# First v unit tile by tile, last three output tiles in halves, and identity matmuls without a reader in TensorE's first pauses

### Which function is being tuned?

```python
def mixer_layer(x, ...):
    h = rms_norm(x, norm_g)
    proj = einsum('btd,de->bte', h, w_in)            # d 1024 -> e 2560
    u, g_pool, v_a, v_b, g_conv = split(proj, 5 x 512)
    pooled = (trailing-window mean of u - u) @ pool_mix * pool_scale
    pool_out = silu(g_pool) * pooled
    v = v_a * sigmoid(v_b)                           # GLU
    c = silu(layer_norm(causal_dwconv(v, 31 taps)))
    conv_out = silu(g_conv) * (c @ pw_w + pw_b)
    return x + concat(pool_out, conv_out) @ w_out, states
y = rms_norm(mixer_layer(x, ...), final_g)
```

### What does the change do?

Three parts. First, `warm(n)` puts n matmuls of the identity on itself into TensorE's program, writing columns of a PSUM bank that `utile(3)` overwrites later; nobody reads them. Second, the first v unit goes tile by tile like u (`v_tiles`, with `v_out` split off `v_unit`), its two weight blocks are cast on ScalarE, `trans(3)` goes behind `utile(2)`, and the copies of u (`uout`) go behind the end of that v unit. Third, `last_two` (tiles 14 and 15, three pieces for tile 15) becomes `last_tiles` (tiles 13, 14 and 15, two halves each): the gain is multiplied into a separate buffer before the norm's factor is known, the factor is then applied on ScalarE, or for the very last half on VectorE, and tile 15 is stored in two halves.

```diff
         def cast_win(m, eng):
             wkey[m] = 'WIN%d' % m
-            S.op(eng, lambda e: e.tensor_copy(out=WIN[:, m, :], in_=STG[m][:]), reads=['STG%d' % m],
-                 writes=['WIN%d' % m])
+            if eng == 'act':
+                act(WIN[:, m, :], STG[m][:], AF.Copy, ['STG%d' % m], ['WIN%d' % m])
+            else:
+                S.op(eng, lambda e: e.tensor_copy(out=WIN[:, m, :], in_=STG[m][:]), reads=['STG%d' % m],
+                     writes=['WIN%d' % m])
...
+            def warm(n):
+                for _ in range(n):
+                    mm(PSB_[bs[3][0]][:, 384:512], IDB[:], IDB[:], True, True, ['IDB'], [bs[3][1]])
...
+        def v_tiles(q, c):
+            bs = [psum(), psum()]
+            held.update(b for b, _ in bs)
+
+            def tile(j, ms=(0, 1)):
+                for i in ms:
+                    m = (MVB, MVA)[i] + c
+                    for k in range(8):
+                        mm(PSB_[bs[i][0]][:, j * 128:(j + 1) * 128], wk(m, k), HT[:, q, k, j * 128:(j + 1) * 128],
+                           k == 0, k == 7, [wkey[m], 'HT%d' % (4 * q + j)], [bs[i][1]])
+
+            def out():
+                held.difference_update(b for b, _ in bs)
+                v_out(q, c, bs[0], bs[1])
+            return tile, out
...
+        def last_tiles():
+            outk = []
+            pend_scale = []
+            for i, p in enumerate(range(NPH - 3, NPH)):
+                q, pq = p // 4, p % 4
+                xr, xk, sc = XR[p % 6], 'XR%d' % (p % 6), 56 + 4 * i
+                for hf in range(2):
+                    sl = slice(hf * 512, hf * 512 + 512)
+                    b, bk = psum()
...
+                        mm(PSB_[b][:], lh, WOUT[:, e_, sl], e_ == 0, e_ == 7, [lk, 'WOUT'], [bk])
+                    pk, fk, ssk = '%s_%d' % (xk, hf), 'XF%d_%d' % (i, hf), 'SSL%d' % (sc + hf)
+                    tt(xr[:, sl], PSB_[b][:], xr[:, sl], ALU.add, [bk, xk], [pk])
+                    S.op('act', lambda e, sl=sl, c=sc + hf, xr=xr: e.activation(
+                        out=JUNKB[:, sl], in_=xr[:, sl], func=AF.Square, scale=1.0 / 32.0,
+                        accum_out=STAT[:, c:c + 1]), reads=[pk, 'STAT'], writes=[ssk, 'JUNKB'])
+                    if i == 0 and hf == 0:
+                        fin_pend()
+                    tt(XF[i][:, sl], xr[:, sl], FGB[:, sl], ALU.mult, [pk, 'FGB'], [fk])
+                    if hf == 0:
+                        ts(STAT[:, sc:sc + 1], STAT[:, sc:sc + 1], EPS_RMS, ALU.add, [ssk], [ssk], eng='pool')
+                        if pend_scale:
+                            pend_scale.pop()()
+                tt(STAT[:, sc:sc + 1], STAT[:, sc:sc + 1], STAT[:, sc + 1:sc + 2], ALU.add,
+                   ['SSL%d' % sc, 'SSL%d' % (sc + 1)], ['SSL%d' % sc], eng='pool')
+                rs, rsk = STAT[:, sc + 2:sc + 3], 'RSL%d' % i
+                tt(rs, STAT[:, sc:sc + 1], NEGH[:, 0:1], ALU.pow, ['SSL%d' % sc, 'NEGH', 'STAT'], [rsk], eng='pool')
+
+                def scale(i=i, p=p, rs=rs, rsk=rsk):
+                    for hf in range(2):
+                        sl = slice(hf * 512, hf * 512 + 512)
+                        fk = 'XF%d_%d' % (i, hf)
+                        if p == NPH - 1 and hf == 1:
+                            ts(XF[i][:, sl], XF[i][:, sl], rs, ALU.mult, [fk, rsk], [fk])
+                        else:
+                            act(XF[i][:, sl], XF[i][:, sl], AF.Copy, [fk, rsk], [fk], scale=rs)
+                        if p == NPH - 1:
+                            S.op('sp' if hf else 'act', lambda e, sl=sl: e.dma_start(out=yp_d[p][:, sl], in_=XF[i][:, sl]),
+                                 reads=[fk], writes=['o_yp%d_%d' % (p, hf)], dma='stl%d' % hf)
+                    if p < NPH - 1:
+                        S.op('sp', lambda e: e.dma_start(out=yp_d[p], in_=XF[i][:]), reads=['XF%d_0' % i, 'XF%d_1' % i],
+                             writes=['o_yp%d' % p], dma='st%d' % (p % 6))
+                pend_scale.append(scale)
+            pend_scale.pop()()
...
         cast_win(9, 'dve')
+        warm(50)
         trans(0)
+        warm(16)
         pre(1)
         utile(0, (0, 1))
         cast_win(10, 'dve')
         cast_win(11, 'dve')
+        warm(38)
         trans(1)
         utile(0, (2, 3))
         utile(1)
         pre(2)
         pre(3)
+        cast_win(0, 'act')
+        warm(36)
         trans(2)
+        warm(14)
+        utile(2)
+        cast_win(4, 'act')
+        vtile, vout = v_tiles(0, 0)
         trans(3)
-        utile(2)
+        vtile(0)
+        vtile(1)
+        vtile(2)
         utile(3)
+        vtile(3)
+        vout()
         uout()
...
-        for m in (0, 4, 1, 5, 2, 6):
+        for m in (1, 5, 2, 6):
             cast_win(m, 'pool')
-        v_unit(0, 0)
         pre(4)
         pre(5)
...
-                if p == NPH - 2:
-                    last_two()
+                if p == NPH - 3:
+                    last_tiles()
                     break
```

More of the change, by code:

```diff
@@ L527, in out, with v_out @@
                     held.discard(bs[c][0])
-            return tile, out
+            return (tile, out, warm) if q == 0 else (tile, out)
         def v_unit(q, c):
             acc, bk = proj(q, MVB + c)
+            v_out(q, c, (acc, bk), None)
+        def v_out(q, c, a, a2):
+            acc, bk = a
+            if a2 is not None:
+                acc = PSB_[acc]
             t = cnt['th'] % 2
@@ L534, in v_unit @@
             act(TH[t][:], acc[:], AF.Tanh, [bk], ['TH%d' % t], scale=0.5)
-            acc2, bk2 = proj(q, MVA + c)
+            acc2, bk2 = proj(q, MVA + c) if a2 is None else (PSB_[a2[0]], a2[1])
             s = q % 2
@@ L773, in fin @@
             return rms(i, xr, xk, 2, n, JUNKB[0:n, :], 'JUNKB')
-        def last_two():
-            def part(p, i, lo, n):
+        def last_tiles():
+            outk = []
+            pend_scale = []
+            for i, p in enumerate(range(NPH - 3, NPH)):
                 q, pq = p // 4, p % 4
[L779 to L840, removed]
@@ new lines, in last_tiles @@
+                xr, xk, sc = XR[p % 6], 'XR%d' % (p % 6), 56 + 4 * i
+                for hf in range(2):
+                    sl = slice(hf * 512, hf * 512 + 512)
+                    b, bk = psum()
+                    for e_ in range(8):
+                        if e_ < 4:
+                            lh, lk = PL[:, e_, p, :], 'MIXP%d_%d' % (q, e_)
+                        else:
+                            lh, lk = MIXC[q % 2][:, e_ - 4, pq * 128:(pq + 1) * 128], 'MIXC%d_%d' % (q % 2, e_ - 4)
+                        mm(PSB_[b][:], lh, WOUT[:, e_, sl], e_ == 0, e_ == 7, [lk, 'WOUT'], [bk])
[11 more added lines that the diff above has]
+                            pend_scale.pop()()
@@ L883, in build_program @@
         JUNKB = at(0, "JUNKB", (128, 1024), BF16)[0]
-        XF = at(16384, "XF", (128, 512), F32)[0]
+        XF = [at(16384 + 4096 * i, "XF%d" % i, (128, 1024), F32)[0] for i in range(3)]
         S.op('pool', lambda e: e.memset(NEGH[:], -0.5), writes=['NEGH'])
@@ L910, in build_program @@
         gain()
-        utile, uout = u_tiles(0)
+        utile, uout, warm = u_tiles(0)
         pre(0)
@@ L1131, in build_program @@
         outs = ['o_ys', 'o_st']
-        outs += ['o_yl0', 'o_yl1'] + ['o_yp%d' % p for p in range(NPH - 1)]
+        outs += ['o_yp15_0', 'o_yp15_1'] + ['o_yp%d' % p for p in range(NPH - 1)]
         S.op('sp', None, reads=outs)
```

### What does the profiler show before the change?

The page is one execution under the profiler, slowest core; times in us unless marked ns, Lnnn a source line. Parts: engine busy times, 40 slices in busy tenths (PEclk is TensorE's granted clock), DMA queues, the critical chain, the costliest instruction groups (busy, mean ns, idle before and its releaser), DMA issues.

```text
span 282.7 us, 4651 instructions; the slowest of 8 cores (281.2 to 282.7 us)
## 1 busy us (share of the span) xinstructions
PE 257.2 (91%) x1776; PEld 142.1 (50%) x1776; DVE 179.3 (63%) x286; ACT 149.4 (53%) x263; POOL 61.9 (22%) x103
## 2 busy tenths in 40 slices
PE   4376999899899999999999899999999999999970
PEld 1276657657444454444566544545444544454440
DVE  1434164455499999999953695348664865667673
ACT  1442634988832468753299727825625634361251
POOL 0129363534502020016100002101201211121222
PEclk9997999999999999999999999999999999999996
DMA  5999999400999743529498039132434542634333
GB/s 127 323 315 339 338 276 336 137 1 2 92 198 155 185 103 103 79 77 223 72 167 151 0 65 301 24 133 89 147 134 162 215 148 92 224 125 176 148 148 148
DMA packets 22952, 44.37 MB, mean 157 GB/s; under 512 B 9649, under 2 KB 13361, under 8 KB 22802
## 3 DMA queue, kind: packets, MB, share of 16 engines
q1 hardware_dynamic: 21154, 38.90, 44.8%
q0 software_dynamic: 1488, 4.85, 11.8%
q10 hardware_dynamic: 288, 0.33, 0.3%
HBM read 38.00 MB, written 10.93 MB: 173 GB/s over the span
## 4 chain that ended last, share of the span: by engine, by line
PE 66%; ACT 14%; DVE 8%; issue 5%; POOL 4%; DMA 2%; SPq 0%; DVEq 0%; ACTq 0%
PE PS L377 60%; PE PS L381 5%; ACT WT L359 5%; ACT HG L428 3%; DVE PL L373 3%; POOL STAT L362 2%; DMA XA<-xp 2%; DVE HG L373 2%; ACT JUNKB L428 2%; ACT HT L359 2%; DVE XR L362 1%; ACT SGP L359 1%; POOL STAT L366 1%; ACT LNOT L359 1%; DVE XR L373 1%
## 5 line engine op out<-in xcount | busy, mean ns | idle before, releaser
L377 PE MATMUL PS<-HT,WIN 128*128 128x512 bf16 (+1 forms) x832 | 149.2, 338 | 4.1 <-ACT HT L359 3.1
L377 PEld LDWEIGHTS PS<-HT,WIN 128*128 128x128 bf16 x832 | 73.3, 102 | 67.9 <-ACT HT L359 4.0
L428 ACT ACTIVATE JUNKB<-XR 128x1024 bf16<-128x1024 f32 x14 | 14.8, 1058 | 47.5 <-DVE XR L362 47.5
L373 DVE SCALAR_TENSOR_TENSOR HG<-XA,STAT,GB 128x1024 bf16<-128x1024 f32 x16 | 22.0, 1373 | 25.0 <-POOL STAT L362 20.7
L366 POOL TENSOR_SCALAR STAT<-STAT 128x1 f32<-128x1 f32 (+2 forms) x32 | 11.1, 347 | 114.2 <-ACT JUNKB L428 75.2
L359 ACT ACTIVATE WT<-WTAB,PP 128x384 bf16<-128x384 f32 x64 | 33.7, 607 | 1.9 <-DMA WTAB<-wtab 1.9
L362 DVE TENSOR_TENSOR XR<-PS,XR 128x512 f32<-128x512 f32 (+1 forms) x33 | 21.8, 671 | 17.7 <-PE PS L377 17.7
L377 PE MATMUL PS<-WOUT,PL 128*128 128x512 bf16 (+1 forms) x132 | 33.0, 373 | 0.0
L377 PE MATMUL PS<-WOUT,MIXC 128*128 128x512 bf16 (+1 forms) x132 | 33.0, 373 | 0.0
L359 ACT ACTIVATE HT<-PS 128x1024 bf16<-128x1024 bf16 x16 | 16.4, 1024 | 17.7 <-PE PS L381 17.6
L373 DVE SCALAR_TENSOR_TENSOR XR<-XR,STAT,FGB 128x1024 f32<-128x1024 f32 (+1 forms) x17 | 20.1, 1185 | 6.3 <-POOL STAT L362 6.3
(11 more groups left out here) (107 smaller groups left out, 271.2 us busy)
## 6 DMA issues: line engine op xcount, KB each, us to landing
XA<-xp SPq DMA_DIRECT2D x16, 512.0 KB, 16.1
XR<-xp SPq DMA_DIRECT2D x16, 512.0 KB, 3.5
yp<-XR SPq DMA_DIRECT2D x15, 512.0 KB, 2.7
STG<-w_in SPq DMA_DIRECT2D x12, 512.0 KB, 16.6
vdram<-VST SPq DMA_DIRECT2D x4, 520.0 KB, 4.6
VS<-vdram SPq DMA_DIRECT2D x4, 520.0 KB, 6.6
WIN<-w_in POOLq DMA_DIRECT2D x2, 1024.0 KB, 15.7
WOUT<-w_out POOLq DMA_DIRECT2D x1, 2048.0 KB, 20.2
```

Of the source, the lines that this page charges most:

```text
L373: S.op('dve', lambda e: e.scalar_tensor_tensor(out=out, in0=a, scalar=s, in1=b, op0=op0, op1=op1), reads=reads, writes=writes)
L377: S.op('pe', lambda e: e.matmul(out, lhsT=lhsT, rhs=rhs, start=start, stop=stop), reads=reads, writes=writes)
L428: S.op('act', lambda e: e.activation(out=junk, in_=xt, func=AF.Square, scale=1.0 / 32.0, accum_out=ss[0:npart, :]), reads=[xk, 'STAT'], wr ...
```

### What were the times without the change?

| what | value |
|---|---|
| time, median of 3 runs (lowest, highest) | 286.11 us (285.19 to 286.24) |
| the profiled execution: its time, and its span | 284.05 us, 282.7 us |
| TensorE (PE) busy | 257.2 us, 91% of the span |
| VectorE, ScalarE, GpSimd busy | 179.3, 149.4, 61.9 us |
| DMA share of its engines in 25.0 to 26.1, 26.1 to 38.0, 38.0 to 49.5, 55.0 to 66.0 us | 1.02, 1.00, 0.98, 0.01 |
| granted TensorE clock in 11.0 to 22.5, 22.5 to 25.0, 25.0 to 26.1, 26.1 to 38.0, 38.0 to 49.5 us | 1.00, 0.94, 0.50, 0.91, 1.00 |
| TensorE idle in 66 to 120, 120 to 200, 200 to 259 us | 1.7, 1.4, 0.1 us |
| end of the last matmul | 274.2 us |
| in the last tiles: add of 512 columns; square of 512 columns with its sum; power step on GpSimd | 0.70; 0.73; 0.57 us |

### What was predicted before the run?

TensorE, never idle for long from 66 us, was taken as the bound, with the head limited by tile arrival and half speed. Head 1.2 us plus end 1.6 us gave 2.8 us less: 283.3 us, range 281.6 to 285.6 us.

### Did it help?

Change in run time: +0.45%.

The changed kernel takes 286.39 us (median of 19 runs, 285.55 to 287.26) where the kernel before takes 285.35 us (median of 19). The ratio is 1.0045, with a 95% interval of 1.0032 to 1.0058: slower by 0.45%, about 1.3 us. The ratio is taken over the fast runs, in which one run of the kernel before, of 307.04 us, has no part; the two medians themselves stand 1.0 us apart.

The account below looks back on a forecast made before the run.

Parts of the forecast that it names:

- 1.2 us at the head: Start of the kernel: tile 4's transposes start near 36.2 us instead of 37.44 us, so the head keeps about 1.2 us.
- 1.6 us at the end: End of the kernel: last factor at about 277.0 us, last stores, half as large, at 277.7 us: 1.6 us less.
- begins near 32.9 us, hardly earlier: Head, ScalarE: tile 4's square, behind the 2.07 us u copies, begins near 32.9 us against 32.95 us before.
- a pause of 2 us: Head: TensorE stands about 2 us before tile 4's transposes, so not all of the earlier v unit's gain lasts.
- the first v unit end at 31 us: Head, TensorE: the first v unit was estimated to end at about 31 us rather than 34.
- the fifty identity matmuls: Before the first transposes: fifty at 61 ns are 3.1 us, fit the 3.61 us there and should hold the speed.
- the mechanism: End: tile 14 scaled and stored early, tile 15's last half less queued, its square waiting on ScalarE to about 275.3 us.
- The rival: Head: half-speed identity matmuls delay tile 0's transposes, late u copies tile 4's HG; loses 3 us, about 287.6 us; slower 0.08.

### Why was the prediction wrong?

The forecast was 283.3 us, faster by 2.8 us: 1.2 us at the head, 1.6 us at the end. The kernel became slower by 0.45%, 286.39 us.

**The main cause: the four copies of u on ScalarE now stand in front of tile 4's square, the first step of forming its HG.** They take 2.06 us, and TensorE then waits 2.06 to 2.15 us on every core for tile 4's transposes, where before it did not wait at all. With these copies alone put behind the squares of tiles 4 and 5, the pause shrinks to 0.2 us and the ratio to the kernel before goes from 1.0045 to 0.9946, 2.8 us. Two other parts of the change do gain when each is put alone into the kernel before: the identity matmuls 0.30%, the new end of the kernel 0.28%. The one order takes both gains back and 0.45% more.

**The step that failed: tile 4's square "begins near 32.9 us, hardly earlier" than before, so that its transposes start at 36.2 us.** The late copies and a pause of 2 us were foreseen; the time at which they come was not. The square began at 34.48 us, 1.6 us later than forecast, and tile 4's transposes at 38.09 us, 1.9 us later. The forecast let the first v unit end at 31 us and the u copies follow at once. But the tanh copy of that unit's first bank, which opens the chain on ScalarE, started at 32.08 us, and its own 0.5 us ahead of the u copies was left out of the sum. In the kernel before it started at 31.26 us in the median core: there the bank was filled first, by eight matmuls over all four tiles, with the unit's second half still to come, while tile by tile it is full only at the last tile. By the trace one reason for the late end is that the fifty identity matmuls did not take 3.1 us but 4.49 to 5.51 us: most of them ran at half speed (5.51 us is 110 ns each, later ones take 60 ns), so tile 0's transposes started at 12.06 to 12.80 us instead of 9.52 to 11.63; and tile 2's, behind more identity matmuls, at 23.00 us instead of 21.88 in the median core. When a copy is moved behind work that ends later than thought, everything behind it moves by as much.

**A pause was priced as a pause only.** On six of eight cores it cost the clock too: in the 2.2 us behind it the granted clock of core 1, one of the two slowest, was 0.57, that is mostly the lower of the two levels, 1.2 of 2.4 GHz, and the sixteen matmuls there took 5.27 to 5.43 us on these cores instead of 3.62. With identity matmuls in the pause no core lost the clock. The Trainium skill, "TensorE: Matmul & The Clock Gate", part "The HAM clock gate", says that the clock is halved after idling; the trace agrees on these six cores, where the sixteen matmuls took 1.65 to 1.81 us longer; on the other two, after a pause as long, it was not halved. Of the measured time this is the smaller part: filling the pause moved the ratio only from 1.0045 to 1.0035, within the intervals. In the trace the two cores that reached the pause last had kept their clock, so the loss fell on cores that were ahead.

**The row of the slowest core was taken for all of them.** The forecast counted its 1.2 us at the head from tile 4's transposes at 37.44 us. These were the latest of eight cores; the other seven stood at 35.70 to 36.59. Against 36.24 us in the median core there was little head start to win, even without the pause: 35.97 us with the u copies moved. The identity matmuls alone leave the median core's span as it was (281.6 us, 281.4 before); what they change is that the cores end within 1.45 us of each other instead of 3.25 us, and the slowest counts. That is another gain than the forecast one.

**The end: the mechanism held in part, the term was twice too large.** The forecast gave the new end 1.6 us; put alone into the kernel before it measured 0.8 us (ratio 0.9972). The forecast let the last half's square start 1.1 us after the last matmul (275.3 after 274.2 us) and the factor be there 1.7 us after that. The square started 2.7 us after it (278.99 after 276.33); the factor then took the 1.7 us, to 280.7. ScalarE takes tile 14's scalings first (277.75 to 279.08 us), and these came late. By the trace that goes back to VectorE, which had stood 1.33 us for tile 12's factor, with a tile 13 add behind it in its order; its last add still starts 0.6 us after the last matmul. These delays were read from the trace only, not tried. Here too the core that the forecast was built on was the exception: from its last matmul to its end it took 8.5 us, the median core 8.82, and 7.97 after the change.

**The rival was nearer than its chance.** The prediction named a slower case of 287.6 us, from late tile 0 transposes and late u copies, at 0.08. Both came, and the size is near: it has the kernel 1.5 us slower, measured are about 1.3. Of its two causes the runs bear out the u copies; the identity matmuls that make tile 0 late gained 0.30% when put in alone.

### What carries over to other kernels?

When an engine works in program order, ask of each moved instruction what now stands behind it, not only what it serves: four copies that nothing was waiting for yet cost 2.8 us because one square followed them. Put the producer of TensorE's next input first and the evacuations after it, as long as the banks they free are not wanted sooner. And read the row you build on from all cores: the slowest one of a single execution can be the exception, and the gain of a repair is what the slowest core gains.

### What did the runs show of the hardware?

- The same fifty matmuls of 128 columns took 4.49 to 5.51 us on the eight cores of one execution; later runs of 36 took 2.17 us, 60 ns each. The same page of the Trainium skill says, in that part, that the number of slow matmuls at a kernel's start differs from run to run; here it differs between the cores of one run, which agrees.
- A pause of 2.1 us cost the clock on six cores and not on two, though it was equally long on all (2.06 to 2.15 us). On those six the clock came back 3.9 to 4.7 us after the pause.
- Before the change, the granted clock is shown as 1.00 from 17.0 to 22.5 us, while 48 matmuls there took 96 ns each and later ones 61 ns. The durations are the better witness; the same page, under "Seeing it yourself", warns that the clock's records in a trace can be unreliable, and this case agrees.
- GpSimd's small step on one column takes 0.22 us, but 1.24 us where it begins while VectorE forms a whole HG tile of 1.28 us. After the change, on core 1:

```profile
35.75 0.22 POOL L366 TENSOR_SCALAR STAT<-STAT 128x1 f32<-128x1 f32 x1 [6.06 <-ACT HG L431]
36.66 1.28 DVE L373 SCALAR_TENSOR_TENSOR HG<-XA,STAT,GB 128x1024 bf16<-128x1024 f32 x1 [3.18 <-POOL STAT L362]
36.79 1.24 POOL L366 TENSOR_SCALAR STAT<-STAT 128x1 f32<-128x1 f32 x1 [0.16 <-ACT HG L431]
```

Such a step, on the path to a factor, here ends 0.1 us after its neighbour. The Trainium skill, "GPSIMD Engine Reference", section "1. Specifications", says that GpSimd shares its way to SBUF with VectorE and contends with VectorE instructions of two SBUF inputs. That product has two, and the rows agree; beside an add with one input from PSUM (274.28 us, 0.68 us) the step, begun at 274.48 us, stays at 0.22 us.
